# Modulation products, router transposes and small loads in another order, and the last modulation half on VectorE

### Which function is being tuned?

```python
mod = silu(c) @ w_ada + b_ada                 # 2048 x 12288: sh1, sc1, gt1, sh2, sc2, gt2
a = rms_norm(x, g_mix_pre) * (1 + sc1) + sh1
z = a @ w_in                                  # 2048 x 3584: q, k, v, u, gate input
y = concat(rms_norm(window_attention(q, k, v)), rms_norm(gelu(u) * spatial(norm(gelu(v2)))))
h = x + gt1 * rms_norm(y @ w_out, g_mix_post)
f = rms_norm(h, g_ffn_pre) * (1 + sc2) + sh2
moe = router_top2(f) over 16 experts, each w_gate, w_up 2048 x 1024 and w_down 1024 x 2048
out = h + gt2 * rms_norm(moe, g_ffn_post)
```

### What was edited?

The VectorE calls `products` are split at other slots and stand elsewhere in its sequence, with half 11 (`LAST`) added; `norm_v` takes the reciprocal roots of both token tiles at once; the spatial mix writes four banks in place of two; the small loads of GpSimd's queue are issued after chunk 3 and not before it; the load of slot 2 of half 4 waits for the first half of chunk 3; the transposes of `h` of both tiles come before the router products, with their copies shared by VectorE and ScalarE; `last_half`, its GpSimd part and its selector are gone, and `widen(LAST)` takes their place.

```diff
 sync:
                 for s in range(4):
                     sp.wait_ge(slot_free[s], n)
+                    if n == FIRST and s == 2:
+                        sp.wait_ge(chunk_in[0], 16)
 gpsimd:
-            for t in range(TT):
-                pool.wait_ge(normed[t], 1)
-            (loads of wsT, gain_v, router_b, w_router)
             for m in range(EARLY_CHUNKS, WIN):
-                if m == WIN - 1:
-                    (selector sel4 made)
+                if m == EARLY_CHUNKS + 1:
+                    (loads of gain_v, wsT, router_b, w_router)
                 load_chunk(m, ...)
-            pool.wait_ge(last_copied, 1)
...
-            nc.gpsimd.tensor_tensor(last_rows, last_rows, gain_rows[:], ALU.mult).then_inc(last_ready, 1)
 scalar:
-            for n in range(4):
-                hT_copy(n)
-            act.wait_ge(slot_free[3], HALVES)
-            nc.scalar.copy(last_rows, last_acc).then_inc(last_copied, 1)
+            wide(LAST)
             square_h(0)
+            hT_copy(1)
+            hT_copy(3)
             square_h(1)
             hT_copy(5)
             hT_copy(7)
 vector:
-            products(5, range(3))
+            products(5, range(2))
 (copies of q0 and k, scores(0))
 norm_v(3)
-            products(5, range(3, 4))
-            products(6, range(2))
+            products(5, range(2, 4))
+            products(6, range(1))
 (probs_out(0), copies of q1, scores(1), norm_v(4))
-            products(6, range(2, 4))
+            products(6, range(1, 4))
 (probs_out(1), gate(5))
+            products(7, range(3))
             for n in range(4):
                 yT_copy(n)
-            products(7, range(4))
+            products(7, range(3, 4))
+            products(8, range(1))
             gate(6)
 (y scaled, yT_copy 4 to 7)
-            products(8, range(4))
+            products(8, range(1, 4))
 (mix_gain(0), products 9 and 10, mix_gain(1) and (2), wait for mod_in, router weights)
-            dve.wait_ge(cols_done, 2)
-            (mod_cols and logit_bias)
+            products(LAST, range(4))
             dve.wait_ge(x2_in, 16)
             for t in range(TT):
                 mix_gain(3, t)
...
                 (h of tile t) .then_inc(h_ready, 1)
+                if t == 0:
+                    (wait cols_done, logit_bias and mod_cols, cols_ready)
+            for n in (0, 2, 4, 6):
+                (copy of hT group n)
             parts_copy(0)
-            for n in (4, 6):
-                (copy of hT group n)
 tensor:
+            widen(LAST)
+            pe.wait_ge(wide_out, HALVES - FIRST)
+            pe.wait_ge(cols_ready, 1)
             for t in range(TT):
                 pe.wait_ge(h_ready, t + 1)
                 (16 transposes of h, tile t)
+            pe.wait_ge(z_out, 2 * (WIN + WOUT))
+            for t in range(TT):
                 (16 router products, tile t)
-                if t == 0:
-                    last_half()
...
-            pe.wait_ge(last_ready, 1)
-            pe.wait_ge(sel4_ready, 1)
-            (two matmuls that sum and spread the last half)
```

More of the change, by code:

```diff
@@ L148, in hybrid_block @@
         router_wide = X[:, 512:1024].rearrange("p (k n) -> p k n", n=32)
-        sel4 = mask[:, 0, :]
         logit_parts = mod_rows[:, 0:TT * P].rearrange("p (t s) -> p t s", t=TT)
@@ L160, in hybrid_block @@
         stats = sb("stats", [P, 96])
-        newton = sb("newton", [P, 12])
+        newton = sb("newton", [P, 24])
         row0 = sb("row0", [P, 1])
-        bn = sb("bn", [P, 6 * 4 + 2 * 4])
+        bn = sb("bn", [P, 6 * 4 + 2 * 8])
         items = sb("items", [1, 32], I32)
@@ L173, in hybrid_block @@
         LAST = HALVES - 1
-        last_acc, last_rows = flat[:, 3072:4096], Gt[:, 0, 0:HALF]
         x_in = [sem(f"x_in{t}") for t in range(TT)]
@@ L188, in hybrid_block @@
         sc1_ready, cols1_done, cols1_ready = (sem(n) for n in ("sc1_ready", "cols1_done", "cols1_ready"))
-        aT_ready, sel4_ready = sem("aT_ready"), sem("sel4_ready")
-        last_copied, last_ready = sem("last_copied"), sem("last_ready")
+        aT_ready = sem("aT_ready")
         x_square = sem("x_square")
@@ L370, in _ @@
             for m in range(EARLY_CHUNKS, WIN):
-                if m == WIN - 1:
[L372 to L376, removed]
+                if m == EARLY_CHUNKS + 1:
+                    pool.dma_start(gain_v, gmlp_g.rearrange("a h d -> a (h d)").broadcast_to([P, HEADS * HD])).then_inc(late_in, 16)
+                    pool.dma_start(wsT.rearrange("p h q -> p (h q)"), w_spatial_T).then_inc(late_in, 16)
+                    pool.dma_start(router_b[:, 0:GROUPS], b_rg[0:1, :].broadcast_to([P, GROUPS])).then_inc(late_in, 16)
+                    pool.dma_start(router_b[:, GROUPS:], b_re.rearrange("a g e -> a (g e)").broadcast_to([P, E])).then_inc(late_in, 16)
+                    pool.dma_start(w_router[:], w_rt.rearrange("(p k) e -> p k e", k=KC)).then_inc(late_in, 16)
                 load_chunk(m, [w_gmlp[2 * (m - EARLY_CHUNKS) + half] for half in range(2)])
@@ L397, in _ @@
                            allow_small_or_imprecise_dtypes=True).then_inc(constants, 1)
-            pool.wait_ge(last_copied, 1)
-            pool.wait_ge(bias_in, 16 * (HALVES - FIRST))
-            pool.wait_ge(gainrow_in, 16 * n_gained[LAST])
-            ch.link(nc.gpsimd.tensor_tensor(last_rows, last_rows, bias_rows[:], ALU.add))
-            nc.gpsimd.tensor_tensor(last_rows, last_rows, gain_rows[:], ALU.mult).then_inc(last_ready, 1)
             pool.wait_ge(list_ready, 1)
@@ L517, in _ @@
                     h = 4 * hh + k
-                    ins = nc.scalar.activation(zv[:, t, O_G + HD * h:O_G + HD * h + HD], ps[:, n % 2, HD * k:HD * k + HD],
+                    ins = nc.scalar.activation(zv[:, t, O_G + HD * h:O_G + HD * h + HD], ps[:, n, HD * k:HD * k + HD],
                                                ACT.Identity, bias=vec_cols[:, 32 + h:33 + h])
@@ L634, in group @@
                     down_copy(i, p, m % 2)
-            act.wait_ge(wide_done, LAST + 1 - FIRST)
-            nc.scalar.copy(Gt[:, 1, HALF:2 * HALF], last_acc).then_inc(wide_out, 1)
             act.wait_ge(cols_ready, 1)
@@ L667, in rsqrt_mean @@
                 w = to.shape[-1]
-                v, y, t = (newton[:, 4 * k:4 * k + w] for k in range(3))
+                v, y, t = (newton[:, 8 * k:8 * k + w] for k in range(3))
                 ch.link(V.tensor_scalar(v, square_sum, 1.0 / n, EPS, ALU.mult, ALU.add))
@@ L835, in norm_v @@
             def norm_v(m):
+                moments = bn[:, 24:40].rearrange("p (h two) -> p h two", two=2)
                 for t in range(TT):
@@ L843, in norm_v @@
                     for h in range(4):
-                        ins = V.bn_aggr(bn[:, 24 + 2 * h:26 + 2 * h], bn[:, 6 * h:6 * h + 6])
+                        ins = V.bn_aggr(moments[:, 4 * t + h, :], bn[:, 6 * h:6 * h + 6])
                     ch.link(ins)
-                    moments = bn[:, 24:32].rearrange("p (h two) -> p h two", two=2)
-                    ch.link(V.tensor_copy(stats[:, 88:92], moments[:, :, 1]))
-                    ch.link(rsqrt_mean(stats[:, 92:96], stats[:, 88:92], 1))
+                ch.link(V.tensor_copy(stats[:, 80:88], moments[:, :, 1]))
+                ch.link(rsqrt_mean(stats[:, 88:96], stats[:, 80:88], 1))
+                for t in range(TT):
+                    v = zv[:, t, CHUNK_AT[m]:CHUNK_AT[m] + CH]
                     for h in range(4):
-                        ins = V.tensor_scalar(v[:, HD * h:HD * h + HD], v[:, HD * h:HD * h + HD], moments[:, h, 0:1],
-                                              stats[:, 92 + h:93 + h], ALU.subtract, ALU.mult)
+                        ins = V.tensor_scalar(v[:, HD * h:HD * h + HD], v[:, HD * h:HD * h + HD], moments[:, 4 * t + h, 0:1],
+                                              stats[:, 88 + 4 * t + h:89 + 4 * t + h], ALU.subtract, ALU.mult)
                     ch.link(ins)
@@ L927, in _ @@
             V.tensor_reduce(shift_part, shifted.rearrange("p k e -> p e k"), AX.X, ALU.add).then_inc(router_ready, 1)
-            dve.wait_ge(cols_done, 2)
-            V.tensor_copy(mod_cols.rearrange("p (n j) -> p n j", j=4),
-                          ps[:, 0, 0:32].rearrange("p (j n) -> p n j", j=4)).then_inc(cols_ready, 1)
-            ch.link(V.tensor_tensor(logit_bias, ps[:, 0, 32:52], router_b[:], ALU.add))
+            products(LAST, range(4))
             dve.wait_ge(x2_in, 16)
@@ L939, in _ @@
                 V.scalar_tensor_tensor(hv[:, t, :], mix[:, t, :], stats[:, 6 + t:7 + t], hv[:, t, :], ALU.mult, ALU.add).then_inc(h_ready, 1)
+                if t == 0:
+                    dve.wait_ge(cols_done, 2)
+                    ch.link(V.tensor_tensor(logit_bias, ps[:, 0, 32:52], router_b[:], ALU.add))
+                    V.tensor_copy(mod_cols.rearrange("p (n j) -> p n j", j=4),
+                                  ps[:, 0, 0:32].rearrange("p (j n) -> p n j", j=4)).then_inc(cols_ready, 1)
             def parts_copy(t):
```

(37 more changed lines are left out.)

### What does the profiler show before the change?

The page is one execution under the profiler, slowest core; times in us unless marked ns, Lnnn a source line. Parts: engine busy times, 40 slices in busy tenths (PEclk is TensorE's granted clock), DMA queues, the critical chain, the costliest instruction groups (busy, mean ns, idle before and its releaser), DMA issues.

```text
span 1432.0 us, 12639 instructions
## 1 busy us (share of the span) xinstructions
PE 1251.0 (87%) x5128; PEld 529.0 (37%) x5128; DVE 400.4 (28%) x781; ACT 181.0 (13%) x325; POOL 29.2 (2%) x76
## 2 busy tenths in 40 slices
PE   4998899999987999997998779899788899977974
PEld 2443355544434535432532223433222253222321
DVE  4665877479834300020010001001002000100104
ACT  3102023311013111100200000110000021000001
POOL 2000000000001000000000000000000000000001
PEclk9999989999998899999999999999999999999998
DMA  9999964679994999999999999999999999999992
GB/s 379 426 428 426 427 259 191 287 285 409 427 406 164 396 393 429 426 429 427 428 428 427 428 427 429 427 427 427 429 427 428 427 429 420 428 428 427 428 427 111
DMA packets 41000, 561.07 MB, mean 392 GB/s; under 512 B 5040, under 2 KB 5056, under 8 KB 6640
## 3 DMA queue, kind: packets, MB, share of 16 engines
q1 hardware_dynamic: 37456, 523.29, 86.5%
q0 software_dynamic: 3040, 36.88, 6.3%
q10 hardware_dynamic: 448, 0.08, 0.0%
HBM read 558.10 MB, written 2.10 MB: 391 GB/s over the span
## 4 chain that ended last, share of the span: by engine, by line
DMA 44%; PE 44%; DVE 9%; ACT 1%; issue 1%; SPq 0%; DVEq 0%; ACTq 0%
DMA ring<-in_w_up 34%; PE ps L1503 13%; DMA ring<-in_w_ada 8%; PE ps L1528 8%; PE ps L1275 8%; PE ps L1450 4%; DVE ring L766 3%; PE ps L1227 2%; DMA ring<-in_w_down 2%; PE ps L1477 2%; PE ps L1464 1%; DVE ring L762 1%; PE ps L1304 1%; PE ps L1203 1%; PE ps L1246 1%
## 5 line engine op out<-in xcount | busy, mean ns | idle before, releaser
L1503 PE MATMUL ps<-ring,X 128*64 128x512 f32 x2048 | 460.3, 598 | 88.4 <-DMA ring<-in_w_up 45.2
L1503 PEld LDWEIGHTS ps<-ring,X 128*64 128x64 f32 x2048 | 140.8, 137 | 403.1 <-issue 252.2
L1528 PE MATMUL ps<-ring,bias_rows 128*64 128x512 f32 x1024 | 228.5, 599 | 11.2 <-DMA ring<-in_w_down 7.4
L1116 DVE TENSOR_TENSOR mod_rows<-mod_rows,ps 128x512 f32<-128x512 f32 x16 | 11.0, 688 | 792.5 <-ACT mod_rows L608 792.5
L1528 PEld LDWEIGHTS ps<-ring,bias_rows 128*64 128x64 f32 x1024 | 71.0, 137 | 156.1 <-issue 135.8
L1275 PE MATMUL ps<-ring,T 128*128 128x512 f32 x256 | 112.5, 600 | 4.7 <-DMA ring<-in_w_gmlp 4.7
L1275 PE MATMUL ps<-ring,A 128*128 128x512 f32 x256 | 111.8, 596 | 1.0 <-DVE A L868 1.0
L766 DVE SCALAR_TENSOR_TENSOR ring<-ring,vec_cols 128x1024 f32<-128x1024 f32 x77 | 98.9, 1285 | 2.8
L1227 PE MATMUL ps<-ring,T 128*128 128x512 f32 x192 | 88.5, 612 | 1.3 <-ACT T L439 1.3
L1275 PEld LDWEIGHTS ps<-ring,T 128*128 128x128 f32 x256 | 48.9, 192 | 66.0 <-issue 60.4
L1275 PEld LDWEIGHTS ps<-ring,A 128*128 128x128 f32 x256 | 49.0, 192 | 63.0 <-issue 61.6
(11 more groups left out here) (243 smaller groups left out, 572.0 us busy)
## 6 DMA issues: line engine op xcount, KB each, us to landing
ring<-in_w_gate SPq DMA_DIRECT2D x64, 2048.0 KB, 21.7
ring<-in_w_up SPq DMA_DIRECT2D x64, 2048.0 KB, 23.3
ring<-in_w_down SPq DMA_DIRECT2D x64, 2048.0 KB, 25.6
ring<-in_w_ada SPq DMA_DIRECT2D x48, 2048.0 KB, 17.8
ring<-in_w_gmlp POOLq DMA_DIRECT2D x8, 2048.0 KB, 14.3
ring<-in_w_out POOLq DMA_DIRECT2D x8, 2048.0 KB, 14.2
ring<-in_w_qkv SPq DMA_DIRECT2D x8, 1536.0 KB, 9.0
X<-in_x SPq DMA_DIRECT2D x2, 1024.0 KB, 6.0
```

The source lines that it names most:

```text
L1503: ins = M.matmul(ps[64 * h:64 * h + 64, q % 2, :], xT[:, k, BLK * m:BLK * m + BLK], ada_slot(s)[:, j, CH * h:CH * h + CH], start=(k == 0), ...
L1528: ins = M.matmul(ps[64 * r:64 * r + 64, 5 + cc, :], w, down_slot(s)[:, j, 1024 * h + CH * cc:1024 * h + CH * cc + CH], start=(k == 0), sto ...
```

### How fast was the old version?

| | |
|---|---|
| time, median of 3 runs | 1434.34 us (1433.71 to 1436.34) |
| the profiled execution's own time, its span | 1433.73 us, 1432.0 us |
| busy share: PE, DVE, ACT, POOL | 87%, 28%, 13%, 2% |
| moved | 561.07 MB, mean 392 GB/s |
| mean granted TensorE clock | 0.978 of full |
| chain that ended last, by engine | DMA 44%, PE 44%, DVE 9%, ACT 1%, issue 1% |

### What was expected?

The expert loop was taken as bound by its loads, so the first expert's start counts: 3 us at h plus 9 us behind it, 12 us less a little for new waits, about 11 us, giving 1423 us (1411 to 1436 us).

### Faster or slower?

About level: a run takes 0.33% more time than it did.

The kernel got slower: 1438.84 us (median of 8 runs, 1437.46 to 1439.29) against 1434.03 us (median of 8, 1430.73 to 1436.34). The ratio is 1.0033, with a 95% interval of 1.0021 to 1.0045, so the loss is small but clear of the noise. The profiled execution took 1439.29 us, its span is 1437.5 us.

A forecast was written before the change was run, and what follows sets the result against it.

The forecast's parts named there:

- the expert loop is bound by its loads: From 540 to 1410 us: DMA share 1.00 at 423 GB/s, so an earlier start of the first expert's products is what counts.
- the hole in the loads is filled: At 280 to 300 us, DMA share 0.28 before: three slots of half 7 fill it, so later loads come earlier.
- the wait of 3.33 us for half 10 goes: VectorE's wait for the weights of half 10, 3.33 us before, should go because later loads come earlier.
- the output projection ends 10 to 13 us earlier: End of the output projection: estimated 10 to 13 us earlier, with fewer products ahead of the copies TensorE waits for.
- the wait for the modulation rows ends near 410 us: VectorE's wait ahead of h, ended at 427.05 us before: taken to end near 410 us, with fewer loads in flight.
- 23 us of products: VectorE after the modulation rows: the last half, sixteen operations of about 1.3 us and two row operations, some 23 us.
- h at about 440 us: VectorE, after the last half: h comes at about 440 us against 442.7 us before, a gain counted as 3 us.
- behind h the chain is 9 us shorter: From h to the first expert: some 9 us shorter, with no last half there and shared copies.
- the strongest way to the other side: Rows still at 427 us, h 16 us later, 9 us returned, about 1441 us; slower by over 0.2% had chance 0.14.

### Why was the prediction wrong?

The forecast was 1423 us (1411 to 1436 us), from 1434 us; the measured time is 1438.84 us. The main cause: the products of the last half (half 11) were put into VectorE's fixed order between the wait for the modulation rows and h. VectorE was idle for 20.42 us until the rows landed at 421.70 us, then multiplied for 23 us, and h of tile 0 came at 452.3 us (449.92 + 2.35) in place of 442.7, although the output projection had ended 3.8 us earlier. With the same products moved ahead of that wait, and nothing else altered, the kernel took 1419.93 us (ratio to before 0.9911 against 1.0033, 17.5 us less), which would be 1421 us beside the 1434.03 us, near the forecast. The Trainium skill (PSUM — Partial Sum Buffer, Engine vs sequencer instructions) says that VectorE's queue is strictly first in, first out. The trace agrees: in the changed kernel no product ran during the 20.42 us at the wait, while with the products moved ahead VectorE multiplied from 398.94 us on and waited only 1.8 and 2.2 us for its last two slots, so most of the weights were there to be used.

Step by step:

- Forecast: the expert loop is bound by its loads, so what counts is when the first expert starts. Right. From that start to the end of the profile it took 954.7 us before, 957.2 after, and 954.4 to 955.6 in four variants of the two kernels. The 2.5 us more in the changed kernel are 1.5 us in the last sixteen matmuls (9.21 against 7.70 us) and 1.0 us in the loop.
- Forecast: the hole in the loads is filled, the wait of 3.33 us for half 10 goes, and the output projection ends 10 to 13 us earlier. The first two came about (DMA share 0.90 in place of 0.28 at 280 to 300 us, no wait for weights left on VectorE from 200 to 400 us), but the projection ended only 3.8 us earlier (432.16 against 435.93 us). Much had been lost at 178 us. The load of slot 2 of half 4 was held for chunk 3; DMA ran at 334 GB/s in 120 to 140 us, VectorE waited 9.37 us for that slot and 3.97 us for a slot of half 5 ahead of the copies of q, and TensorE waited 12.27 us for those copies (4.93 us before). With the hold left out, that wait was 0.42 us and the kernel took 1429.78 us, 0.9973 of before, 8.6 us less than the changed kernel by its ratio. The forecast had not counted this added wait.
- Forecast: the wait for the modulation rows ends near 410 us, 17 us earlier than before. This is the step that turned the sign. It ended at 421.70 us, 5.4 us earlier: the last of the loads was issued at 402.25 us, only 2 us earlier than before (404.20 us), and the rows took 19.5 us from that issue to VectorE's start, 3.4 us less than before (22.9 us). With the second load of x (2 MB) held back until they had landed their time in flight fell from 19.3 to 15.5 us and the kernel took about 3.7 us less, so the large loads beside them are part of the reason. How much of the rest is the loads' own time was not tried.
- Forecast: after that wait come 23 us of products, then h at about 440 us. The 23 us was exact (423.88 to 446.95 us); h came 12.3 us later than forecast, 11.7 us of it because the wait ended later.
- Forecast: behind h the chain is 9 us shorter. Right in kind, 6.6 us in size: 34.6 us from h to the first expert before, 28.0 us after. TensorE's mean granted clock at 440 to 460 us was 0.59 of full, against 0.83 before. Its long wait does not explain the missing 2.4 us, since with the products moved ahead the stretch took 29.0 us; what does is not shown.
- Named as the strongest way to the other side: rows still at 427 us, h 16 us later, about 1441 us. The mechanism is the one that happened, with smaller sizes: rows at 421.7 us, h 9.6 us later, 1438.84 us. The forecast knew that the products stood behind the wait; it set the end of that wait too early.

The sum as measured: 3.8 us gained before the projection's end, 13.4 us lost from there to h (6.7 us before, 20.1 after), 6.6 us gained behind h: the first expert 3.0 us later, and 2.5 us more up to the end, 5.5 us in the two profiles and 4.8 us in the medians. With the early part of the change alone, and the last half left on TensorE, the kernel gained only about 2 us (ratio 0.9986), so that part did not cover the loss.

### What carries over to other kernels?

When work moves to an engine that has time to spare, look at where in that engine's order it stands: idle time is of use only if the work is in front of the wait that makes it. Here one and the same block of 23 us stood behind a wait of 20 us, and moving it ahead of that wait made the kernel 17.5 us faster by the ratios of medians, 13.8 us of it by the profiles in the stretch that the move acts on. And a load that is held so that another lands first is to be priced where the work behind both goes on: this hold took 3.3 us off one wait of TensorE (4.46 to 1.19 us), but it made VectorE late with the copies that TensorE needs next, and TensorE left that second wait 5.9 us later (178.39 against 172.48 us). The two remedies were tried one at a time, at ratios to before of 0.9911 and 0.9973; what they give together was not tried.

### What did the runs show of the hardware?

Small loads were slow while two other queues were full. The modulation rows are three loads of 8, 8 and 16 KB. DMA queues of the changed kernel from 403 to 421 us (packets, MB, share of the time of 16 engines):

```profile
q0 software_dynamic: 366, 3.87, 51.5%
q1 hardware_dynamic: 351, 3.56, 47.0%
q10 hardware_dynamic: 303, 0.03, 1.3%
```

The row loads are q10: 0.03 MB took as long as 3.87 and 3.56 MB beside it. In shorter stretches the packets of the three queues are nearly equal in number: 68, 78 and 67 at 407 to 412 us in the changed kernel, and 140, 140 and 137 in the same stretch without the hold. Where q0 had almost nothing to send (2 packets at 412 to 417 us, with the second load of x held back), q1 got 227 packets through and q10 194, against 98 and 108 in that stretch of the changed kernel. The Trainium skill (DMA: Bandwidth & Descriptors, Queues, rings and completion order) says that each DMA engine goes round between the queues that have work, a packet at a time. The counts agree with turns of equal number; whether a packet of the profile is one such turn can't be seen here.

TensorE's clock was low behind its long wait. After 13.88 us without work the four matmuls that sum the last half over the partitions took 3.78 us, at a granted clock of 0.50 (1.2 GHz, at 447 to 451 us). The same four took 1.96 us at 1.00 (2.4 GHz, at 429 to 431 us) with the products moved ahead, where TensorE had been busy up to them. A short wait was followed by either: after 2.26 us of it four such matmuls took 3.61 us in the changed kernel (granted clock 0.66 at 400 to 405 us) and 1.96 us with the second load of x held back (1.00 at 400 to 402 us).
